# A three-pass float32 transformer step on one core: a reordered opening, memory work moved into the first feed-forward loop, and another order of the windowed attention

## The edit

- Opening: x is loaded in two column halves and the first two weight units in two halves by k; transposes, splits and the first four weight halves' products are interleaved by these parts.
- The squares, scaling, transposes and splits of `mem` move from the first step to steps 2 and 3 of the first feed-forward block, which are taken out of its loop; their banks are 0 to 3 in place of 4 to 7.
- Feed-forward blocks: in the first and last step one split comes earlier on ScalarE and VectorE, and the last residual additions lie between splits; the transposes of the small vectors lie between two down halves.
- Windowed attention: the six groups are taken as 0, 3, 1, 4, 2, 5, so that the scores of heads on rows 0 to 63 and on rows 64 to 127 alternate. VectorE does all six groups' logits in a row, with one split among them. Key and value projections go to banks 4 and 5, and the scores wait for the value copy only in the last pair.
- The transposed probabilities of all three attentions go to banks 0, 1, 6, 7, 2, 3 (before 6, 7, 0, 1, 2, 3), and the waits for the copies of banks 6 and 7 come later.

```diff
-SWA_GROUPS = [g for h in (0, 4)
-              for g in ((0, [h, h + 1, h + 2, h + 3], 128), (1, [h, h + 1], 256), (1, [h + 2, h + 3], 256))]
-MOBA_GROUPS = SWA_GROUPS
+MOBA_GROUPS = [g for h in (0, 4)
+               for g in ((0, [h, h + 1, h + 2, h + 3], 128), (1, [h, h + 1], 256), (1, [h + 2, h + 3], 256))]
+SWA_GROUPS = [MOBA_GROUPS[n] for n in (0, 3, 1, 4, 2, 5)]
+PROBT_BANK = (0, 1, 6, 7, 2, 3)
...
                 if u == 0:
-                    sp.dma_start(dst[:, :, 0:P], src[:, :, 0:P]).then_inc(sem["first_half_loaded"], 16)
-                    sp.dma_start(dst[:, :, P:UC], src[:, :, P:UC]).then_inc(raw_ready[slot], 16)
+                    x_rows = a["x"][0].rearrange("(t p) d -> p t d", p=P)
+                    sp.dma_start(x[:, :, 0:512], x_rows[:, :, 0:512]).then_inc(sem["x_loaded"], 16)
+                    sp.dma_start(dst[:, 0:4, :], src[:, 0:4, :]).then_inc(sem["first_part_loaded"], 16)
+                    sp.dma_start(x[:, :, 512:D], x_rows[:, :, 512:D]).then_inc(sem["x1_loaded"], 16)
+                    sp.dma_start(dst[:, 4:KD, :], src[:, 4:KD, :]).then_inc(raw_ready[slot], 16)
+                    return
...
+                if u == 1:
+                    sp.dma_start(dst[:, 0:4, :], src[:, 0:4, :]).then_inc(sem["second_part_loaded"], 16)
+                    sp.dma_start(dst[:, 4:KD, :], src[:, 4:KD, :]).then_inc(raw_ready[slot], 16)
                     return
                 sp.dma_start(dst, src).then_inc(raw_ready[slot], 16)
 
-            for t, name in enumerate(("x_loaded", "x1_loaded")):
-                sp.dma_start(x[:, t, :], a["x"][0].rearrange("(t p) d -> p t d", p=P)[:, t, :]).then_inc(sem[name], 16)
...
                 gate_low()
+                split(i, base + 2)
                 if j == 0:
                     up_low()
                     if after_sums is not None:
                         after_sums()
                     silu()
                 else:
-                    split(i, base + 2)
                     silu()
                     split(i, base + 3)
...
+                if j == NJ - 1:
+                    split(i, base + 4)
...
-                if n_ffn[0] == 1:
-                    xT_his(COL_OF["mem"], memT_hi, by_bank=True)
                 if n_ffn[0] == 6:
                     y_hi(1, lambda n: (yT_hi[:, 0:2, :], halves(bank[:, 5, :])))
                 ffn_step(f, 1)
-                with act.Fori(0, LOOPS) as i:
-                    ffn_step(f, 2, i)
-                    ffn_step(f, 3, i)
+                first_j = first_loop_step(n_ffn[0] - 1)
+                if n_ffn[0] == 1:
+                    memory_squares()
+                    ffn_step(f, 2, after_hidden=lambda: xT_his(COL_OF["mem"], memT_hi, by_bank=True))
+                    ffn_step(f, 3)
...
+            xT_his(COL_OF["ffn1"], xT_hi, ks=range(2))
+            act.wait_ge(sem["first_part_loaded"], 16)
+            first_split(0, early, "first_hi_ready")
+            xT_his(COL_OF["ffn1"], xT_hi, ks=range(2, 4))
+            first_split(1, early, "first_hi_ready")
+            xT_his(COL_OF["ffn1"], xT_hi, ks=range(4, KD))
+            act.wait_ge(raw_ready[0], landed[0])
+            first_split(0, late, "hi_ready")
+            first_split(1, late, "hi_ready")
+            act.wait_ge(sem["second_part_loaded"], 16)
+            first_split(2, early, "first_hi_ready")
+            first_split(3, early, "first_hi_ready")
             act.wait_ge(sem["x_loaded"], 16)
             act.wait_ge(sem["x1_loaded"], 16)
-            norm(COL_OF["ffn1"], loaded=True)
-            splits(LEAD - 1)
-            memory_squares()
+            mean_square(0)
+            act.wait_ge(raw_ready[1], landed[1])
+            first_split(2, late, "hi_ready")
+            first_split(3, late, "hi_ready")
+            mean_square(1)
+            v_next[0] = 4
+            splits(LEAD - 4)
...
             soft = softmax_exp(SWA_GROUPS, True)
-            next(soft)
-            next(soft)
+            for _ in range(4):
+                next(soft)
             evac(v + 12, conv_c[:, 1, :], 6)
...
-            def add_residual(scale):
+            def add_residual(scale, between=None):
 
                 for t, n in ((0, 0), (0, 1), (1, 0)):
                     c.next("acc_ready")
                     residual_part(t, n, scale)
+                    if between is not None and (t, n) == (0, 0):
+                        between()
...
+                if j == NJ - 1:
+                    split(i, base + 5)
+                    add_residual(0.5, between=lambda: split(i, base + 6))
+                else:
+                    for n in range(4 if j else 3, n_splits):
+                        split(i, base + n)
...
+            dve.wait_ge(sem["half_done"], v + 9)
+            dve.tensor_tensor(swa_k, bank[:, 4, 0:T], scale_row[:, :], ALU.mult).then_inc(sem["proj_sb"], 1)
             conv_product(0)
-            dve.wait_ge(sem["half_done"], v + 9)
-            dve.tensor_tensor(swa_k, bank[:, 2, 0:T], scale_row[:, :], ALU.mult).then_inc(sem["proj_sb"], 1)
-            splits(2)
+            split()
             conv_taps(0)
             dve.wait_ge(sem["bias_masked"], 1)
             soft = logits(SWA_GROUPS, True, True)
             norms = normalise(SWA_GROUPS, True)
             next(soft)
             next(soft)
-            next(soft)
-            splits(2)
-            next(soft)
+            split()
+            for _ in soft:
+                pass
+            next(norms)
             next(norms)
             splits(2)
-            next(soft)
-            next(soft)
+            next(norms)
             next(norms)
             splits(2)
             for _ in norms:
                 pass
             probT_copies(SWA_GROUPS, 1)
...
+                    for pair in ((0, 1), (2, 3)):
+                        for n in pair:
+                            pe.wait_ge(sem["first_lo_ready"], n + 1)
+                            for k in range(4):
+                                if n == 0:
+                                    c.next("xT_lo_ready")
+                                wide_product(n, n, k)
+                            if n == 0:
+                                pe.wait_ge(sem["x1_loaded"], 16)
+                                for t in range(NT):
+                                    x_transposes(t, range(4, KD))
+                        for n in pair:
+                            pe.wait_ge(sem["lo_ready"], n + 1)
+                            for k in range(4, KD):
+                                if n == 0:
+                                    c.next("xT_lo_ready")
+                                last = wide_product(n, n, k)
+                            last.then_inc(sem["half_done"], 1)
                 else:
                     opening(range(v0, v0 + 4), lambda n, k: wide_product(v0 + n, n, k))
                 if late:
                     c.skip("residual", 4)
...
+                for j in range(2, first_j):
+                    gate_up(j)
+                    down(j - 1, v0 + 6 * j + 2, between=memory if j == 2 else None)
...
                 gate_up(NJ - 1)
-                down(NJ - 2, v0 + 6 * (NJ - 1) + 2)
-                if n_ffn[0] == 1:
-                    vectors()
+                down(NJ - 2, v0 + 6 * (NJ - 1) + 2, between=vectors if n_ffn[0] == 1 else None)
...
+            def score_pair(groups, pair, q_of, k_of):
+
+                (t, heads, nk), (_, others, _) = (groups[g] for g in pair)
+                for n in range(len(heads)):
+                    for g, h in zip(pair, (heads[n], others[n])):
+                        last = pe.matmul(bank[:, g, n * nk:(n + 1) * nk], q_of(h, t), k_of(h, nk), start=True, stop=True)
+                        if n == len(heads) - 1:
+                            last.then_inc(sem["scores"], 1)
...
+                    if PROBT_BANK[g] in (6, 7):
+                        c.next("nat_sb")
...
 
                 c.next("mem_normed", 2)
-                pe.wait_ge(sem["scale_ready"], 1)
+                pe.wait_ge(sem["gate_summed"], 3)
+                pe.wait_ge(sem["up_summed"], 3)
...
-            transposed(take(), bank[:, 2, 0:T], X)
-            natural(take(), bank[:, 3, 0:T].rearrange("p (t f) -> p t f", t=NT), X)
+            pe.wait_ge(sem["scale_ready"], 2)
+            transposed(take(), bank[:, 4, 0:T], X)
+            natural(take(), bank[:, 5, 0:T].rearrange("p (t f) -> p t f", t=NT), X)
             c.next("q_ready", 2)
...
-            c.next("nat_sb", 3)
-            score_groups(SWA_GROUPS,
-                         lambda h, t: q_sb[64 * (h // 4):64 * (h // 4) + 64, h % 4, t * P:(t + 1) * P],
-                         lambda h, nk: swa_k[64 * (h // 4):64 * (h // 4) + 64, 0:nk])
+            for pair in ((0, 1), (2, 3), (4, 5)):
+                if 5 in pair:
+                    c.next("nat_sb", 3)
+                score_pair(SWA_GROUPS, pair,
```

(70 more changed lines are left out.)

135 lines of the change are left out of this document (77 added, 58 removed).

## What the kernel has to compute

```python
mem_n = rmsnorm(mem, mem_norm)
for l in range(2):
    x = x + 0.5 * swiglu(rmsnorm(x, ffn1_norm[l]), gate, up, down)      # FF = 2816
    h = rmsnorm(x, mix_norm[l])
    x = x + (even_mixer(h) if l == 0 else odd_mixer(h))  # conv + windowed attention (SWA) | MoBA
    x = x + memory_cross_attention(rmsnorm(x, xa_norm[l]), mem_n, ...)
    x = x + 0.5 * swiglu(rmsnorm(x, ffn2_norm[l]), ...)
# second block: swiglu, conv module + gated linear attention, swiglu, gated input; final rmsnorm
```

## Baseline

| | before |
|---|---|
| the profiled execution's own time, and its span | 1634.01 us, 1632.2 us |
| PE busy | 1582.2 us (97%) |
| PEld busy | 1375.0 us (84%) |
| DVE busy | 1129.4 us (69%) |
| ACT busy | 832.2 us (51%) |
| chain that ended last | PE 84%, DVE 9%, ACT 4%, issue 2% |
| PE busy in 0 to 10, 10 to 20, 20 to 30, 30 to 40 us | 3.94, 5.25, 10.00, 7.03 us |
| PE busy in 240 to 250, 250 to 260, 280 to 290 us | 8.25, 10.00, 7.48 us |

### Its profile

One profiled execution on the slowest core, in us unless ns is written; L12 is line 12 of the kernel. 1 busy time (PEld: TensorE's weight loads), 2 busy tenths in 40 slices (PEclk: granted clock), 3 DMA queues, 4 the chain that ended last, 5 costly groups with the idle time before them and its releaser, 6 DMA issues.

```text
span 1632.2 us, 23824 instructions
## 1 busy us (share of the span) xinstructions
PE 1582.2 (97%) x9061; PEld 1375.0 (84%) x9061; DVE 1129.4 (69%) x1601; ACT 832.2 (51%) x1160; POOL 74.9 (5%) x139
## 2 busy tenths in 40 slices
PE   6999998999999999999999999999999999999997
PEld 5888888898888888889988888878888898788885
DVE  6776667757766676665756876677766796676666
ACT  5554544545455554545555455545545541555454
POOL 3000001000000000000001800000000000000000
PEclk9999998999999999999999999999999999999999
DMA  8755553444655465554434555636555451365551
GB/s 267 236 174 203 180 181 111 132 166 135 231 182 202 132 215 196 190 196 156 155 121 138 181 206 180 202 126 212 176 205 167 129 181 41 121 232 199 186 186 47
DMA packets 209278, 280.59 MB, mean 172 GB/s; under 512 B 5166, under 2 KB 184792, under 8 KB 209208
## 3 DMA queue, kind: packets, MB, share of 16 engines
q1 hardware_dynamic: 206832, 274.50, 50.5%
q0 software_dynamic: 1360, 3.80, 0.7%
q10 hardware_dynamic: 1016, 1.32, 0.3%
HBM read 278.55 MB, written 2.63 MB: 172 GB/s over the span
## 4 chain that ended last, share of the span: by engine, by line
PE 84%; DVE 9%; ACT 4%; issue 2%; DMA 0%; DVEq 0%; SPq 0%; ACTq 0%
PE bank L1495 34%; PE bank L1546 29%; PE bank L1545 13%; DVE w_lo L910 4%; ACT w_hi L506 2%; PE bank L1548 2%; PE bank L1945 2%; PE bank L1710 1%; PE bank L1602 1%; PE bank L1728 1%; ACT xT L534 1%; DMA raw<-in_ffn_w_gate 0%; DVE x L1002 0%; DVE arena L1136 0%; DVE xT L950 0%
## 5 line engine op out<-in xcount | busy, mean ns | idle before, releaser
L910 DVE TENSOR_TENSOR w_lo<-raw,w_hi 128x1024 fp32r<-128x1024 f32 x518 | 618.5, 1225 | 245.4 <-ACT w_hi L506 244.6
L1546 PE MATMUL bank<-xT,w_hi 128*128 128x512 f32 x2112 | 741.9, 399 | 13.7 <-DVE w_lo L910 7.8
L506 ACT ACTIVATE w_hi<-raw 128x1024 fp32r<-128x1024 f32 x518 | 530.1, 1051 | 154.0 <-PE bank L1546 84.0
L1545 PE MATMUL bank<-xT,w_lo 128*128 128x256 f32 x1848 | 518.6, 281 | 0.0
L1546 PEld LDWEIGHTS bank<-xT,w_hi 128*128 128x128 f32 x2112 | 386.2, 189 | 92.5 <-DVE w_lo L910 13.8
L1545 PEld LDWEIGHTS bank<-xT,w_lo 128*128 128x128 f32 x1848 | 351.4, 190 | 12.7
L1495 PE MATMUL bank<-w_hi,hid_hi 128*128 128x512 f32 x528 | 207.3, 393 | 0.0
L1495 PE MATMUL bank<-w_hi,hid_lo 128*128 128x512 f32 x528 | 205.6, 389 | 0.0
L1495 PE MATMUL bank<-w_lo,hid_hi 128*128 128x512 f32 x528 | 205.5, 389 | 0.0
L1495 PE MATMUL bank<-xT,w_hi 128*128 128x256 f32 x800 | 148.5, 288 | 1.9 <-DVE w_lo L910 1.1
L1495 PEld LDWEIGHTS bank<-xT,w_hi 128*128 128x128 f32 x800 | 126.2, 194 | 5.2 <-issue 3.4
(11 more groups left out here) (259 smaller groups left out, 1629.8 us busy)
## 6 DMA issues: line engine op xcount, KB each, us to landing
raw<-in_ffn_w_up SPq DMA_DIRECT2D x44, 1024.0 KB, 5.4
raw<-in_ffn_w_down SPq DMA_DIRECT2D x44, 1024.0 KB, 5.5
raw<-in_ffn_w_in SPq DMA_DIRECT2D x44, 1024.0 KB, 5.1
raw<-in_ffn_w_gate SPq DMA_DIRECT2D x43, 1024.0 KB, 5.4
raw<-in_ffn_w_out SPq DMA_DIRECT2D x22, 1024.0 KB, 5.4
raw<-in_w_in SPq DMA_DIRECT2D x10, 1024.0 KB, 5.3
raw<-in_xa_w_kv SPq DMA_DIRECT2D x8, 1024.0 KB, 5.0
raw<-in_od_w_in SPq DMA_DIRECT2D x8, 1024.0 KB, 5.6
```

Of the source, the lines that this page charges most:

```text
L506: act.activation(hi, src, ACT.Copy).then_inc(sem["hi_ready"], 1)
L910: dve.tensor_tensor(lo, src, hi.bitcast(F32), ALU.subtract).then_inc(sem["lo_ready"], 1)
L1545: pe.matmul(bank[:, b, T:2 * T], lo, xT_hi[:, k, :], start=False, stop=False)
L1546: last = pe.matmul(bank[:, b, :], hi, xT[:, k, :, :], start=k == 0, stop=k == KD - 1)
```

## A guess before measuring

TensorE, 97% busy, was taken to bound the kernel, so only its stalls and slow stretches could be won. Opening 6, windowed attention 6 and feed-forward ends 2 summed to 14 us: 1634.8 - 14 = 1621 us, range 1611 to 1629.

## Measured

Change in run time: -1.5%.

The kernel after took 1610.78 us (median, 1609.19 to 1612.29); the kernel before, beside it, 1635.26 us. The ratio is 0.9851, interval 0.9839 to 0.9864: 24.5 us less. The profiled execution after took 1612.29 us, the slowest of its four, against 1634.01 us before, so the two traces show 21.7 of the 24.5 us.

The account below looks back on a forecast made before the run.

Parts of the forecast that it names:

- Windowed attention: Term for the windowed attention: shorter scores, less low clock and fewer waits at the probability transposes; net 5 to 9 us, say 6.
- some of this remains, since short 64-row products remain: Windowed attention: part of the lowered clock at scores and products behind (0.63 against 0.40 us a pair) stays.
- overlap of the row halves: Windowed attention: the scores' 7.47 us shrink by about 2 to 3 us if alternating row halves overlap.
- The earlier end of the waits at the transposes of probabilities: Windowed attention: earlier scores let VectorE finish its logits earlier, so most of 2.2 us of waits goes.
- Feed-forward blocks: Term for the feed-forward ends: transposes of x wait 5.6 us in 11 places for residuals; 2 us should come back.
- earlier splits and the small vectors' new place should give back 2 us: Feed-forward ends: 2 us less of the 5.6 us that transposes of x wait for residuals in 11 places.
- Opening: Term for the opening: earlier products and two waits gone, less what the moved `mem` work costs; net 4 to 8 us, say 6.
- The products should start about 4 us earlier: Opening: with x and weights arriving by halves, the first weight products start about 4 us earlier.
- The two later waits should go: Opening: TensorE's waits of 2.1 us for a weight split and 3.0 us for `mem` work go, 5.1 us together.
- 2 to 4 us come back: Opening: loss because `mem` falls where VectorE is some 70% busy and TensorE waits for banks to be emptied; 2 to 4 us.
- The bank changes of the other attentions: Attentions other than the windowed one: the changed banks are worth under 1 us.

## Review

### Why the prediction was wrong

The direction was right. The time was forecast at 1621 us, range 1611 to 1629; it was 1610.8 us, just below the range. The gain was forecast at 14 us and was 24.5 us. Two of its three terms were far too small (by 4 us in the windowed attention, by 8 us in the feed-forward blocks) and one was too large (by 5.6 us in the profiled execution, the opening).

**Windowed attention: 6 us forecast, 10.3 us in the traces. The mis-sized step is "some of this remains, since short 64-row products remain".** None of it remained at the scores. Before, TensorE idled 1.75 us ahead of the scores for a copy that they did not need yet; its granted clock then went from 1.00 to 0.50, 2.4 to 1.2 GHz, and stayed there some ten microseconds, over the scores (7.47 us) and the weight products behind them (0.63 us a pair against 0.40 us). After, without the wait, the clock stayed at 1.00 and the scores took 2.89 us. The forecast priced the scores at 2 to 3 us less, by overlap of the row halves, where 4.6 us were gained, most of it clock: with the heads of a group again in sequence in the kernel after, the scores took only 3.44 us, at a clock of 1.00.

Two parts of the change remove this loss. The wait brings the fall: five of five executions with it fell to 0.50 in the scores, none of six without it. Put back into the kernel after with its scores group by group, it brought 0.50 again, scores of 5.07 us instead of 3.44 us, and the work behind the attention began 3.7 us later (1612.0 us in all instead of 1608.1 us). The order of the groups decides how long the clock stays low behind the wait: in the kernel before, where the wait stands, changing the row half after each group cut the scores from 7.5 to 8.0 us to 4.96 us, the low clock from 10.2 to 3.4 us and the time from the start of the windowed attention to the next feed-forward block from 161.1 to 156.8 us; changing it after each head gave 4.48 us and 156.2 us, and 1627.9 us in all. Why that order holds the clock low is not shown, nor whether it would do so without the wait, as no run had the old order and no wait. The Trainium skill, "TensorE: Matmul & The Clock Gate", section "Part 1: The HAM clock gate", says that half rate is the default and that activity releases it; the traces agree, 0.50 behind the idle 1.75 us and 1.00 again under dense products, though in the kernel before only after some 4.5 us of them. The same page of the Trainium skill, section "Part 3: Packing small matmuls", says that tiles on different row groups overlap; 2.89 against 3.44 us at the full clock agrees, a sixth and no more.

The earlier end of the waits at the transposes of probabilities was right in sum (2.5 us gone). VectorE's six groups of logits in a row carry 1.4 us of it: with them broken up, a wait of 1.0 us was back and the work behind the attention began 1.4 us later, which the whole time hides (1610.5 us), because the clock did not fall behind the next wait in that execution. And 2.1 us came back where the next weights' load, splits and a residual now end last; the clock fell behind that new wait of 2.0 us, for another 1.6 us. In the first cross attention, counted in the same 10.3 us, two waits of 0.7 us for ScalarE went, which the forecast did not have.

**Feed-forward blocks: 2 us forecast, some 10 us in the traces.** The step was "earlier splits and the small vectors' new place should give back 2 us": it priced only TensorE's waits at the transposes of x, 5.6 us in 11 places. The largest wait for a weight split, 5.6 us in the fifth block, was not looked for; it fell to 2.9 us, and with half of the slow clock behind it (6.8 us at 0.50 before, 3.4 us after) the block gained 4.0 us. Undoing the earlier third split of the first step alone gave 183.9 us for that block, as before (184.0), against 180.0 us, and 1615.6 us in all. The last step's order was worth 0.5 to 0.8 us in each of the six blocks (3.8 us together), the first step's split 0.2 to 0.4 us in each of four, and in these four the two roughly make up the 0.9 to 1.1 us gained. At the end of the first block 2.3 us were gained, where a wait of 2.1 us for the residual, behind the small vectors, went; 0.5 us of them are the last step's order, and the new place of the small vectors was not run alone.

**Opening: 6 us forecast, 0.4 us in the traces.** "The products should start about 4 us earlier" was right: 8.4 us against 12.7 us. "The two later waits should go" failed: in place of the 2.1 us for a weight split came waits of 0.6 and 1.8 us, and the 3.0 us ahead of the transposes of `mem` were 4.0 us at their new place. "2 to 4 us come back" was too little: the lead of 6.3 us at the second step, which held the work on `mem` still to be done, was 0.1 us at the fourth, behind that wait of 4.0 us and a clock of 0.66 over 10 us, which the sum had not counted. Put back at the old place in the new opening, `mem` had a wait of 6.4 us and again 0.66 over 10 us, and the kernel took 1612.1 us. Its work needs VectorE, which is 78 to 86% busy at the new place (forecast: some 70%) and 88 to 91% at the old, and was only moved, not removed. Four executions with the same opening and an undisturbed clock ahead of `mem` were 1.4 to 1.8 us further ahead at the last step than the profiled kernel after, so the term is some 2 us there, and still a third of the forecast.

The bank changes of the other attentions were forecast under 1 us; the stretch with the second pair of attentions gained 1.0 us, beside the 1.4 us of waits in the first cross attention, and no run split them further.

**The main cause of the 24.5 us** is the windowed attention, 10.3 us, and in it the removal of the wait of 1.75 us ahead of the scores and of the 10.2 us at half clock behind it, by two means: no wait (3.7 us when it alone was taken away) and another order of the groups (4.3 us alone). The second cause is one split moved ahead of a long chain of VectorE, 4 us in the fifth block alone (183.9 against 180.0 us).

What stays open, beside what is said above: 2.8 us between the medians' difference and that of the profiled executions. The executions after differ by 3 us; in the profiled one the clock fell also in the opening (0.86 from 20 to 30 us) and behind waits of 2.0 and 2.9 us, and in the run with only the alternation undone it did not (1.00 at all three), which makes 4.6 us of span between these two executions.

### What to carry to other kernels

Price a wait of TensorE by the granted clock behind it as well as by its length: 1.75 us of idling cost some 7 us here (itself, and 5.1 us for 10.2 us at half clock) where the products on half the rows behind it ran three groups on one half and three on the other, and the low clock lasted a third as long with another order. Look first for a wait that stands ahead of such products and take it away; where it must stay, change the row half after each group. At the full clock the turns are worth little: 0.55 us here. When work is moved out of a crowded stretch, add up the engine that does it at the new place too: a lead of 6.3 us was 0.1 us two steps later. Compare the stretch of an edit with the clock in view: one execution of this kernel fell to 0.50 behind a wait and the next did not, and that hid a loss of 1.4 us. And ahead of a chain of norm and broadcast on VectorE, one more weight split buys TensorE's time.

### What the runs showed of the hardware

- A wait of 1.75 us ahead of the 64-row products was followed by a clock of 0.50 in all five executions that had it; in the six without it the clock stayed at 1.00 through the scores. Behind the wait of 2.0 us at the transposes of x it fell in some (0.58 over 4 us after) and not in others (1.00 with the alternation undone), and so behind 2.9 us in the fifth block (0.58 after; 1.00 with the alternation undone), the instructions there being the same:

```profile
1088.00:1092.00 4.00, 4.00 (x12) 3.18 (x11) 4.00 (x5) 1.57 (x3) 0.00 (x0) 0.58 0.49 145
```

```profile
1085.50:1089.50 4.00, 4.00 (x19) 3.32 (x18) 3.71 (x5) 1.43 (x3) 0.00 (x0) 1.00 0.61 199
```

Above the kernel after, below the one with the alternation undone, windows of 4 us behind that wait. Such a fall moves the fifth block by 1.6 us from one execution to the next (four of them took 180.0 us, one 178.3 us).

- PE at full busy share was no sign of full speed: in the ten microseconds at 0.50 the windows read 2.00 of 2.00.

- The products on 64 rows, at the full clock, took 3.44 us with two or four heads of one row half in sequence and 2.89 us with the halves in turn, 16% less. With 1.75 us of idling ahead of them the low clock lasted 10.2 us in two executions of one order of the groups, and 3.4 us in three executions of orders that change the half more often.
